# Output of attention computed transposed, two heads on the two halves of PSUM's partitions, and its norm done in three parts

## Chip, cores and metric

The kernel runs on the 8 cores of one Trainium2 chip. Each core takes 128 of the 1,024 tokens and runs the same program on its own part, with no exchange between cores. The metric is the device time of the slowest core, in microseconds (us).

## What is computed

One layer of an encoder. The tokens are normalised, projected once into six parts of 512 columns (B, C, h for a gated convolution, q, k, v for attention over a band of 576 keys in 8 heads of 64), both mixers' outputs are normalised in groups of 64 columns, joined and projected by `w_out` onto the residual, and an MLP with squared ReLU follows.

```python
def group_rms_norm(y, g, group):
    yf = y.reshape(shp[:-1] + (shp[-1] // group, group))
    yf = yf * lax.rsqrt(jnp.mean(yf * yf, axis=-1, keepdims=True) + EPS)
    return yf.reshape(shp) * g

    p = jax.nn.softmax(scores, axis=-1)
    o = jnp.einsum("bnhqk,bnkhd->bnqhd", p, v_band)
...
        y_mix = jnp.concatenate(
            [group_rms_norm(y_conv, conv_out_g[l], CONV_GROUP),
             group_rms_norm(y_attn, attn_out_g[l], HEAD_DIM)], axis=-1)
        x = x + jnp.einsum("bsc,cd->bsd", y_mix, w_out[l])
        xn = rms_norm(x, norm_mlp_g[l])
        hid = jnp.square(jax.nn.relu(jnp.einsum("bsd,df->bsf", xn, w_mlp_in[l])))
        x = x + jnp.einsum("bsf,fd->bsd", hid, w_mlp_out[l])
```

## The kernel before

Every engine has its own program, written out by hand; they meet at semaphores, and each engine runs its list strictly in the order in which it is written. The order of the calls is therefore the schedule.

Weights come in 46 groups of 1 MB (4 tiles of 128x512) and go through SyncE's one DMA queue in the order of use (L350 to L357). Each load waits until the group that had its slot is used up; three extra slots, `raw_more`, lie where scores and probabilities were, so their loads wait for the attention (L351 to L354). For each group ScalarE makes a rounded high part (`high`, L436) and VectorE the remainder (`low`, L649); groups named in `POOL_ONLY` (L68) have their remainder made by GpSimd (L385). A product with a weight tile is three TensorE products: high by high, high by low, low by high (`group`, L902, lines L912 to L914). One row of a group is those three for one of its four tiles, on 512 columns.

Attention works on one head after another. `score_pair` (L994) multiplies the queries and keys of two heads, which lie on the two halves of the partitions; the scores of a pair fill banks 4 to 7 of PSUM. On VectorE `scores` (L776) adds the bias and takes the row's extreme into `prob`, ScalarE's `exps` (L556) makes the exponentials and their sum `esum`, TensorE's `prob_transposes` (L1009) turns `prob` into PSUM, VectorE's `keep_probs` (L785) copies it to `pT`, and `values` (L1020) multiplies it by `V`. `prob` and `pT` have two slots each. In `values` the transposed probabilities (128x128) are the weights that TensorE holds, and 64 columns of `V` stream over them; the output of a head has the tokens on the partitions and 64 columns.

The exponentials are not divided by their sum: the norm of each head swallows the factor, if `EPS` times the squared sum is added to the mean square. The norm runs in two halves of four heads: ScalarE squares (`out_square`, L561), VectorE sums each head's 64 columns and adds the squared sums of exponentials (`out_sum`, L791), ScalarE takes Ln and Exp for a first root (`out_root`, L566), VectorE improves it by one Newton step on four columns and scales the output into `on` (`out_norm`, L804). TensorE then transposes `on` (`transposes`, L928), VectorE multiplies by the gain (`y_gain`, L689), and ScalarE and VectorE split the result into a high and a low part (`y_high`, `y_low`), the left operand of `output` (L1064). `output(a, half, rows)` multiplies the convolution's (a = 0) or attention's (a = 1) four tiles by `w_out`'s columns of one half; the groups are `W_O + 2 * a + half`, which are 12 to 15.

TensorE's order around the change is L1047 to L1095, VectorE's L819 to L872, ScalarE's L574 to L608. Behind it VectorE adds the residual (`h_half`, L844), TensorE transposes `h` (`h_transposes`, L1077), and the MLP follows (L1125 to L1143). Each core's queries sit at the end of the band, so all eight programs do the same work.

## Time and profile before

| | us |
|---|---|
| median of 3 runs | 228.65 (228.39 to 229.12) |
| the profiled execution | 228.72 |
| its span on the slowest core (core 6) | 226.9 |
| spans of the eight cores | 225.5 to 226.9 |
| TensorE busy | 218.1 |
| VectorE busy | 174.2 |
| ScalarE busy | 140.5 |
| GpSimd busy | 28.8 |

The rows come from one execution on the slowest core. A row of the order in time gives the start, the length, the engine, the line, the operation with its output and inputs, the shape and the number of instructions, and in brackets how long the engine was idle before and what released it. PE is TensorE, DVE is VectorE, ACT is ScalarE, POOL is GpSimd, SPq SyncE's queue. A TensorE instruction's length has a tail in which the next one already runs, so the spacing of starts, not the length, is what an instruction costs in a series. In a product's shape, `128*128` is the weights (contraction by columns) and the second shape is what streams over them.

### The profile page before, as it was taken

Reading aid. Unit: us, or ns where it says so; the run is one execution under the profiler, and the core shown is the slowest. Engines: PE = TensorE matmul, PEld = TensorE weight load, DVE = VectorE, ACT = ScalarE, POOL = GpSimd, SP = SyncE. Lnnn points to the kernel's source line nnn. Section 1 sums busy time; section 2 is a strip of 40 time slices with the busy share of each in tenths; the row PEclk is TensorE's granted clock in tenths of the full one; section 3 lists DMA queues with packets and bytes.
Section 4 is the critical chain, followed back from the end, with each engine's and each line's share of the span. In section 5 each row is a group of like instructions: output and inputs, shape, how many; then the busy total and the mean of one; then the engine's idle time right before and its main releaser. Section 6 shows DMA issues by size and latency. Waiting matters only on the chain.

```text
span 226.9 us, 2749 instructions; the slowest of 8 cores (225.5 to 226.9 us)
## 1 busy us (share of the span) xinstructions
PE 218.1 (96%) x1064; PEld 176.0 (78%) x1064; DVE 174.2 (77%) x183; ACT 140.5 (62%) x152; POOL 28.8 (13%) x19
## 2 busy tenths in 40 slices
PE   8798999999999998999999999999999999999993
PEld 8366888767788877888988787888888888888882
DVE  2587677889899824656775799989999999998832
ACT  2564977556981525665435498498878787878600
POOL 1214500000083850002500000000000000000000
PEclk9889999999999999999999999999999999999999
DMA  5999999999997995338788599999999999998002
GB/s 114 286 343 319 334 332 344 331 339 284 313 278 205 271 277 161 116 109 207 230 232 302 211 263 321 321 347 326 344 344 331 339 341 342 348 329 329 7 0 92
DMA packets 11743, 60.48 MB, mean 267 GB/s; under 512 B 1491, under 2 KB 1747, under 8 KB 5714
## 3 DMA queue, kind: packets, MB, share of 16 engines
q1 hardware_dynamic: 11586, 60.30, 83.5%
q8 instruction: 8, 0.13, 0.2%
q14 instruction: 5, 0.04, 0.1%
q10 hardware_dynamic: 144, 0.01, 0.1%
HBM read 59.26 MB, written 0.52 MB: 263 GB/s over the span
## 4 chain that ended last, share of the span: by engine, by line
PE 73%; DVE 13%; DMA 4%; POOL 4%; ACT 2%; issue 1%; SPq 1%; DVEq 0%; POOLq 0%; ACTq 0%
PE ps L912 20%; PE ps L914 20%; PE ps L913 20%; DVE wlo L651 6%; PE ps L1026 4%; POOL t L391 4%; DMA xraw<-x_first 3%; PE ps L1017 2%; PE ps L1005 2%; DVE xlo L642 2%; PE ps L1113 2%; PE ps L936 1%; DVE wlo L646 1%; DMA us<-ext 1%; PE ps L918 1%; PE ps L917 1%
## 5 line engine op out<-in xcount | busy, mean ns | idle before, releaser
L651 DVE TENSOR_TENSOR wlo<-raw,whi 128x2048 fp32r<-128x2048 f32 x36 | 83.0, 2319 | 9.7 <-ACT whi L430 9.2
L430 ACT ACTIVATE whi<-raw 128x2048 fp32r<-128x2048 f32 (+1 forms) x45 | 75.3, 1683 | 12.4 <-PE ps L914 9.6
L912 PE MATMUL ps<-whi,xhi 128*128 128x512 f32 x112 | 45.9, 410 | 3.0 <-DVE wlo L646 1.8
L913 PE MATMUL ps<-whi,xlo 128*128 128x512 f32 x112 | 44.3, 395 | 0.0
L914 PE MATMUL ps<-wlo,xhi 128*128 128x512 f32 x112 | 44.2, 395 | 0.0
L912 PEld LDWEIGHTS ps<-whi,xhi 128*128 128x128 f32 x112 | 21.2, 190 | 11.1 <-issue 2.8
L912 PE MATMUL ps<-whi,hT 128*128 128x512 f32 x64 | 25.3, 395 | 0.4 <-DVE hT L859 0.4
L912 PE MATMUL ps<-whi,hidT 128*128 128x512 f32 x64 | 25.6, 400 | 0.0
L914 PEld LDWEIGHTS ps<-wlo,xhi 128*128 128x128 f32 x112 | 21.4, 191 | 4.7
L913 PE MATMUL ps<-whi,hidT 128*128 128x512 f32 x64 | 24.9, 390 | 0.0
L913 PE MATMUL ps<-whi,hT 128*128 128x512 f32 x64 | 24.9, 389 | 0.0
L913 PEld LDWEIGHTS ps<-whi,xlo 128*128 128x128 f32 x112 | 21.4, 191 | 3.9
L651 DVE TENSOR_TENSOR wlo_more<-raw_more,whi 128x2048 fp32r<-128x2048 f32 x9 | 20.3, 2287 | 1.0 <-ACT whi L430 0.9
L914 PE MATMUL ps<-wlo,hidT 128*128 128x512 f32 x52 | 20.3, 391 | 0.0
L430 ACT ACTIVATE whi<-raw_more 128x2048 fp32r<-128x2048 f32 x9 | 17.1, 1912 | 2.8 <-PE ps L914 2.8
L914 PE MATMUL ps<-wlo,hT 128*128 128x512 f32 x40 | 15.6, 391 | 0.0
L912 PEld LDWEIGHTS ps<-whi,hT 128*128 128x128 f32 x64 | 12.0, 188 | 3.4 <-DVE hT L859 0.8
L913 PEld LDWEIGHTS ps<-whi,hT 128*128 128x128 f32 x64 | 12.0, 188 | 2.4
L913 PEld LDWEIGHTS ps<-whi,hidT 128*128 128x128 f32 x64 | 12.0, 188 | 2.3
L912 PEld LDWEIGHTS ps<-whi,hidT 128*128 128x128 f32 x64 | 12.0, 188 | 2.3
L642 DVE TENSOR_TENSOR xlo<-xraw,xhi 128x512 fp32r<-128x512 f32 (+1 forms) x7 | 9.8, 1399 | 2.9 <-ACT xhi L430 2.7
L558 ACT ACTIVATE prob<-prob,negm 128x640 f32<-128x640 f32 x8 | 6.6, 826 | 8.5 <-DVE negm L781 8.5
(116 smaller groups left out, 295.1 us busy)
## 6 DMA issues: line engine op xcount, KB each, us to landing
raw<-w_all SPq DMA_DIRECT2D x37, 1024.0 KB, 12.3
raw_more<-w_all SPq DMA_DIRECT2D x9, 1024.0 KB, 12.4
bias<-bias SPq DMA_DIRECT2D x8, 320.0 KB, 4.2
raw<-w_first SPq DMA_DIRECT2D x8, 256.0 KB, 7.3
xback<-xtok SPq DMA_DIRECT2D x4, 512.0 KB, 15.6
xraw<-xT SPq DMA_DIRECT2D x3, 512.0 KB, 13.1
xraw<-x_first SPq DMA_DIRECT2D x4, 256.0 KB, 7.2
cprm<-convp SPq DMA_DIRECT2D x1, 1024.0 KB, 10.5
```

Of the source, the lines that this page charges most:

```text
L391: nc.gpsimd.tensor_tensor(o[:, :], a, b, op).then_inc(s[sem], 1)
L430: return act.activation(o, i, ACT.Copy, **kw)
L558: act.activation(prob[:, n % 2], prob[:, n % 2], ACT.Exp, bias=negm[:, n:n + 1], scale=-1.0, accum_out=esum[:, n:n + 1]).then_inc(s["exp_d ...
L642: vec.tensor_tensor(xlo[:, t, k], xraw[:, t, k], xhi[:, t, k].bitcast(F32), ALU.subtract).then_inc(s["x_lo"], 1)
L651: vec.tensor_tensor(low_of(g), raw_of(g), whi[:, g % NHI].bitcast(F32), ALU.subtract).then_inc(s["lo_v"], 1)
L912: mm(o, lhs(0, j), hi_, start=start and j == 0, stop=False)
L913: mm(o, lhs(1, j), hi_, start=False, stop=False)
L914: last = mm(o, lhs(0, j), lo_, start=False, stop=stop and j == GK - 1)
L1005: op = mm(score_at(odd)[:, a], qS[r, q, u], kS[r, k, u, a * SW:(a + 1) * SW], start=(n == 0), stop=(n == 2))
L1017: op = nc.tensor.transpose(psf[:, PT0 + j * P:PT0 + (j + 1) * P], prob[:, n % 2, j * P:(j + 1) * P], ident[:, :])
L1026: op = mm(ps[:, O_BANK[n // HPART], o], pT[:, n % 2, j * P:(j + 1) * P], V[:, NS - 1 - j, n * HD:(n + 1) * HD], start=(j == 0), stop=(j == ...
L1113: op = nc.tensor.transpose(ps[:, HID_BANK[f % 2], t * P:(t + 1) * P], hid2[:, f % 2, t * P:(t + 1) * P], ident[:, :])
```

## The change

`values(u)` now works on a pair of heads. `V`'s 64 columns of a head are the weights and the 128 columns of transposed probabilities stream; the output is transposed, the head's 64 columns on the partitions (even head on 0 to 63, odd head on 64 to 127) and the tokens on the columns. `on`, its transposes and `y_gain` of the attention go. `out_square` squares the transposed output, and `norm_sums`, new on TensorE, sums the squares over each head's 64 partitions by a product with `blocks` (ones in two 64x64 blocks) and adds the squared sums of exponentials by a product of `es2`, spread over 64 columns, with the identity. Ln, Exp and the Newton step run on whole tiles of tokens instead of four columns, and `out_norm` writes output x gain x root straight into the tile that `y_high` reads. The norm has three parts: heads 0 to 3, 4 and 5, 6 and 7. `pT` has a third slot. The rounding remainder of group 14 moves from VectorE to GpSimd. The order on TensorE, VectorE and ScalarE is rewritten: rows of `output` stand between the products of attention.

```diff
-POOL_ONLY = (W_O + 3,)
+POOL_ONLY = (W_O + 2, W_O + 3)
...
+PT_RING = 3
...
-        pT = put("pT", [P, 2, BANDW])
+        pT = put("pT", [P, PT_RING - 1, BANDW])
+        pT_last = put("pT_last", [P, BANDW], F32, cbase + 16 * KB)
...
-        on = put("on", [P, HALF], F32, cbase + 2 * KB)
+        rr0 = put("rr0", [P, HALF], F32, cbase + 2 * KB)
+        rr = put("rr", [P, HALF], F32, cbase + 4 * KB)
+        blocks = put("blocks", [P, P])
...
-        ACC_BANK = (4, 5)
-        O_BANK = (0, 1)
+        ACC_BANK = (1, 4)
+        O_BANK = (0, 0, 5, 3)
+        SUM_BANK = (6, 7, 6)
...
-        HPART = NHEAD // 2
-        Y_TILES = (slice(0, GK), slice(GK, GK + GK // 2), slice(GK + GK // 2, KD))
+        UNITS = (slice(0, 2), slice(2, 3), slice(3, 4))
+        Y_TILES = (slice(0, GK),) + tuple(slice(GK + c.start, GK + c.stop) for c in UNITS)
...
+        def part_cols(a):
+            return slice(UNITS[a].start * P, UNITS[a].stop * P)
+
+        def pT_at(n):
+            return pT[:, n % PT_RING] if n % PT_RING < PT_RING - 1 else pT_last[:, :]
         def part_heads(a):
-            return slice(a * HPART, (a + 1) * HPART)
+            return slice(2 * UNITS[a].start, 2 * UNITS[a].stop)
...
                 elif g == MORE_FROM + NMORE - 1:
-                    sp.wait_ge(s["pv_done"], NHEAD)
+                    sp.wait_ge(s["pv_done"], NPAIR)
...
+            nc.gpsimd.memset(blocks[:, :], 0.0).then_inc(s["blocks_set"], 1)
+            pool.wait_ge(s["blocks_set"], 1)
+            for odd in range(2):
+                nc.gpsimd.memset(blocks[head_rows(odd), head_rows(odd)], 1.0).then_inc(s["blocks_set"], 1)
+            pool.wait_ge(s["blocks_set"], 3)
...
             def out_square(a):
-                act.wait_ge(s["pv_done"], HPART * (a + 1))
-                act.activation(osq[:, a * HALF // 2:(a + 1) * HALF // 2], ps[:, O_BANK[a], 0:HALF // 2], ACT.Square
-                               ).then_inc(s["osq_done"], 1)
+                act.wait_ge(s["pv_done"], UNITS[a].stop)
+                act.activation(osq[:, part_cols(a)], ps[:, O_BANK[UNITS[a].start], part_cols(a)], ACT.Square).then_inc(s["osq_done"], 1)
 
             def out_root(a):
 
-                act.wait_ge(s["es_done"], 2 * a + 2)
-                hs = part_heads(a)
-                act.activation(nsd[:, N_ATTN, hs], es2[:, hs], ACT.Ln, scale=1.0 / HD).then_inc(s["root_done"], 1)
+                act.wait_ge(s["osum_done"], a + 1)
+                r0 = rr0[:, part_cols(a)]
+                act.activation(r0, ps[:, SUM_BANK[a], part_cols(a)], ACT.Ln, scale=1.0 / HD).then_inc(s["root_done"], 1)
                 act.wait_ge(s["root_done"], 2 * a + 1)
-                act.activation(nsd[:, N_ATTN, hs], nsd[:, N_ATTN, hs], ACT.Exp, scale=-0.5).then_inc(s["root_done"], 1)
+                act.activation(r0, r0, ACT.Exp, scale=-0.5).then_inc(s["root_done"], 1)
...
             high(14)
             v_keep(4)
+            exps(4)
+            exps(5)
             high(15)
-            for n in range(4, 6):
-                exps(n)
             out_square(0)
             exps(6)
+            out_root(0)
             exps(7)
-            out_root(0)
             y_high(1)
             out_square(1)
             out_root(1)
+            out_square(2)
+            y_high(2)
+            out_root(2)
             high(16)
-            y_high(2)
+            y_high(3)
             high(17)
...
-                if n >= 2:
-                    dve.wait_ge(s["pv_done"], n - 1)
-                vec.tensor_copy(pT[:, n % 2], psf[:, PT0:PT0 + BANDW]).then_inc(s["pt_read"], 1)
+                if n >= PT_RING:
+                    dve.wait_ge(s["pv_done"], (n - PT_RING) // 2 + 1)
+                vec.tensor_copy(pT_at(n), psf[:, PT0:PT0 + BANDW]).then_inc(s["pt_read"], 1)
             def out_sum(a):
 
                 hs = part_heads(a)
-                dve.wait_ge(s["exp_done"], HPART * (a + 1))
+                dve.wait_ge(s["exp_done"], hs.stop)
                 vec.scalar_tensor_tensor(es2[:, hs], esum[:, hs], HD * EPS, esum[:, hs], ALU.mult, ALU.mult
                                          ).then_inc(s["es_done"], 1)
-                dve.wait_ge(s["osq_done"], a + 1)
-                vec.tensor_reduce(nss[:, N_ATTN, hs], heads(osq[:, a * HALF // 2:(a + 1) * HALF // 2]), AX.X, ALU.add
-                                  ).then_inc(s["oss_done"], 1)
-                dve.wait_ge(s["es_done"], 2 * a + 1)
-                dve.wait_ge(s["oss_done"], a + 1)
-                vec.tensor_tensor(es2[:, hs], es2[:, hs], nss[:, N_ATTN, hs], ALU.add).then_inc(s["es_done"], 1)
             def out_norm(a):
 
-                hs = part_heads(a)
-                r0, r = nsd[:, N_ATTN, hs], nrs[:, N_ATTN, hs]
+                r0, r = rr0[:, part_cols(a)], rr[:, part_cols(a)]
                 dve.wait_ge(s["root_done"], 2 * a + 2)
-                vec.scalar_tensor_tensor(r, es2[:, hs], -0.5 / HD, r0, ALU.mult, ALU.mult).then_inc(s["newton_done"], 1)
+                vec.scalar_tensor_tensor(r, ps[:, SUM_BANK[a], part_cols(a)], -0.5 / HD, r0, ALU.mult, ALU.mult).then_inc(s["newton_done"], 1)
                 dve.wait_ge(s["newton_done"], 3 * a + 1)
                 vec.tensor_tensor(r, r, r0, ALU.mult).then_inc(s["newton_done"], 1)
                 dve.wait_ge(s["newton_done"], 3 * a + 2)
                 vec.scalar_tensor_tensor(r, r, 1.5, r0, ALU.add, ALU.mult).then_inc(s["newton_done"], 1)
                 dve.wait_ge(s["newton_done"], 3 * a + 3)
-                c = slice(a * HALF // 2, (a + 1) * HALF // 2)
-                vec.tensor_tensor(heads(on[:, c]), heads(ps[:, O_BANK[a], 0:HALF // 2]), per_head(r, HPART), ALU.mult
-                                  ).then_inc(s["norm_done"], 1)
+                for i, u in enumerate(range(UNITS[a].start, UNITS[a].stop)):
+                    c = slice(u * P, (u + 1) * P)
+                    op = vec.scalar_tensor_tensor(y_tmp(a + 1)[:, i], ps[:, O_BANK[u], c], pv[:, G_Y + GK + u:G_Y + GK + u + 1],
+                                                  rr[:, c], ALU.mult, ALU.mult)
+                op.then_inc(s["yg_done"], 1)
...
             scores(2)
             scores(3)
-            low(14)
-            for n in range(2, 6):
-                keep_probs(n)
-                scores(n + 2)
+            keep_probs(2)
+            scores(4)
+            keep_probs(3)
+            scores(5)
+            keep_probs(4)
+            scores(6)
+            out_sum(0)
+            keep_probs(5)
+            scores(7)
+            out_norm(0)
             keep_probs(6)
-            out_sum(0)
+            out_sum(1)
+            y_low(1)
             keep_probs(7)
-            out_norm(0)
-            y_gain(1)
-            y_low(1)
-            out_sum(1)
             out_norm(1)
-            y_gain(2)
+            out_sum(2)
             y_low(2)
+            out_norm(2)
+            y_low(3)
             low(16)
...
-            def values(n):
-                pe.wait_ge(s["pt_read"], n + 1)
-                if n == 0:
+            def values(u):
+                pe.wait_ge(s["pt_read"], 2 * u + 2)
+                if u == 0:
                     pe.wait_ge(s["v_done"], NS)
-                o = slice(n % HPART * HD, (n % HPART + 1) * HD)
                 for j in range(NS):
-                    op = mm(ps[:, O_BANK[n // HPART], o], pT[:, n % 2, j * P:(j + 1) * P],
-                            V[:, NS - 1 - j, n * HD:(n + 1) * HD], start=(j == 0), stop=(j == NS - 1))
+                    for odd in range(2):
+                        n = 2 * u + odd
+                        op = mm(ps[head_rows(odd), O_BANK[u], u * P:(u + 1) * P], V[:, NS - 1 - j, n * HD:(n + 1) * HD],
+                                pT_at(n)[:, j * P:(j + 1) * P], start=(j == 0), stop=(j == NS - 1))
                 op.then_inc(s["pv_done"], 1)
+
+            def norm_sums(a):
+
+                pe.wait_ge(s["osq_done"], a + 1)
+                pe.wait_ge(s["es_done"], a + 1)
+                if a == 0:
+                    pe.wait_ge(s["blocks_set"], 3)
+                if a == 2:
+                    pe.wait_ge(s["newton_done"], 1)
+                mm(ps[:, SUM_BANK[a], part_cols(a)], blocks[:, :], osq[:, part_cols(a)], start=True, stop=False)
+                for n in range(part_heads(a).start, part_heads(a).stop):
+                    u, odd = n // 2, n % 2
+                    op = mm(ps[head_rows(odd), SUM_BANK[a], u * P:(u + 1) * P], es2[:, n:n + 1].broadcast_to([P, HD]), ident[:, :],
+                            start=False, stop=(u == UNITS[a].stop - 1))
+                op.then_inc(s["osum_done"], 1)
...
             score_pair(1)
             project_values(4, 0)
+            prob_transposes(2)
             project_values(4, 1)
             score_pair(2)
+            prob_transposes(3)
             values(0)
-            prob_transposes(2)
...
-            values(1)
-            prob_transposes(3)
-            values(2)
-            values(3)
-            prob_transposes(4)
-            score_pair(3)
-            prob_transposes(5)
-            values(4)
-            values(5)
-            prob_transposes(6)
...
             pe.wait_ge(s["y_lo"], 1)
             output(0, 0, range(0, 1))
+            score_pair(3)
+            prob_transposes(4)
+            values(1)
+            prob_transposes(5)
+            output(0, 0, range(1, 2))
+            pe.wait_ge(s["sm_done"], NHEAD)
+            norm_sums(0)
+            prob_transposes(6)
+            values(2)
+            output(0, 0, range(2, 3))
             prob_transposes(7)
-            values(NHEAD - 2)
-            values(NHEAD - 1)
-            transposes(N_ATTN, on[:, 0:HALF // 2])
+            norm_sums(1)
+            used(output(0, 0, range(3, GK)))
+            values(3)
...
-            used(output(0, 0, range(1, GK)))
+            output(0, 1, range(0, 1))
+            norm_sums(2)
+            output(0, 1, range(1, 3))
             pe.wait_ge(s["y_lo"], 2)
             output(1, 0, range(0, 2))
-            output(0, 1, range(0, 1))
-            transposes(N_ATTN + 1, on[:, HALF // 2:HALF])
-            output(0, 1, range(1, 3))
             pe.wait_ge(s["y_lo"], 3)
-            output(1, 0, range(2, GK)).then_inc(s["proj_done"], 1)
+            output(1, 0, range(2, 3))
+            pe.wait_ge(s["y_lo"], 4)
+            output(1, 0, range(3, GK)).then_inc(s["proj_done"], 1)
             used(output(0, 1, range(3, GK)))
             output(1, 1, range(0, 1))
             h_transposes(0)
```

## Rows read from the trace of the kernel before

**Rows 1.** The page: the chain that ended last, by engine.

```profile
PE 73%; DVE 13%; DMA 4%; POOL 4%; ACT 2%; issue 1%; SPq 1%; DVEq 0%; POOLq 0%; ACTq 0%
```

**Rows 2.** Busy by stretch: length, PE, PEld, DVE, ACT, POOL, clock, DMA share, GB/s.

```profile
103.60:131.20 27.60, 27.26 (x192) 23.68 (x192) 18.61 (x39) 13.19 (x23) 4.54 (x1) 1.00 0.78 248
...
137.70:223.50 85.80, 85.78 (x392) 70.62 (x392) 75.89 (x48) 59.88 (x44) 0.00 (x0) 1.00 0.84 286
```

**Rows 3.** Order in time, TensorE's wait before the last transposes, and its releaser.

```profile
115.79 0.82 DVE L789 COPY pT<-ps 128x640 f32<-128x640 f32 x1 [1.11 <-PE ps L1017]
...
116.76 0.74 PE L1017 MATMUL ps<-ident,prob 128*128 128x128 f32 x5 [0.31 <-DVE pT L789]
```

**Rows 4.** Order in time, TensorE: two rows of output.

```profile
125.32 0.40 PE L914 MATMUL ps<-wlo,yT 128*128 128x512 f32 x1
125.75 0.49 PE L912 MATMUL ps<-whi,yT 128*128 128x512 f32 x1
```

**Rows 5.** Instructions of lines L1026 and L1017: length in ns, least/median/most.

```profile
L1026 PE MATMUL ps<-V,pT x80: 222/275/323, 104.7 to 119.5; 128*128 128x64 f32 x80
...
L1017 PE MATMUL ps<-ident,prob x40: 270/273/322, 93.0 to 117.2; 128*128 128x128 f32 x40
```

**Rows 6.** Order in time, TensorE: two heads of the values' product.

```profile
108.18 2.41 PE L1026 MATMUL ps<-V,pT 128*128 128x64 f32 x20
```

**Rows 7.** Order in time, TensorE: a score pair and what follows.

```profile
89.03 1.15 PE L1005 MATMUL ps<-kS,qS 64*128 64x320 f32 x12
...
90.45 0.40 PE L913 MATMUL ps<-whi,xlo 128*128 128x512 f32 x1
```

**Rows 8.** Order in time, TensorE: 34-column products between 128-column ones.

```profile
43.00 0.39 PE L914 MATMUL ps<-wlo,xhi 128*128 128x512 f32 x1
43.23 0.39 PE L917 MATMUL ps<-whi,xext 128*34 128x512 f32 x1
...
43.69 0.39 PE L912 MATMUL ps<-whi,xhi 128*128 128x512 f32 x1
```

**Rows 9.** Order in time, TensorE: transposes of the normalised output.

```profile
119.58 0.39 PE L936 MATMUL ps<-ident,on 128*128 128x128 f32 x2
119.73 0.48 PE L912 MATMUL ps<-whi,yT 128*128 128x512 f32 x1
```

**Rows 10.** Order in time, VectorE: copy, scores, Newton step, scaling, remainder, residual.

```profile
106.64 0.82 DVE L789 COPY pT<-ps 128x640 f32<-128x640 f32 x1 [1.31 <-PE ps L1017]
107.38 0.81 DVE L781 CUSTOM_DVE_ANT_0 prob<-ps,bias 128x640 f32<-128x640 f32 x1
...
118.66 0.16 DVE L813 SCALAR_TENSOR_TENSOR nrs<-nrs,nsd 128x4 f32<-128x4 f32 x1
118.85 0.42 DVE L816 TENSOR_TENSOR on<-ps,nrs 128x256 f32<-128x256 f32 x1
...
125.62 2.29 DVE L651 TENSOR_TENSOR wlo<-raw,whi 128x2048 fp32r<-128x2048 f32 x1
127.82 0.69 DVE L847 TENSOR_TENSOR h<-ps,xown 128x512 f32<-128x512 f32 x1
```

**Rows 11.** Order in time, ScalarE: a square, Ln on four columns, a high part.

```profile
110.81 0.36 ACT L563 ACTIVATE osq<-ps 128x256 f32<-128x256 f32 x1
...
117.31 0.21 ACT L570 ACTIVATE nsd<-es 128x4 f32<-128x4 f32 x1 [1.68 <-DVE es L802]
...
122.40 1.90 ACT L430 ACTIVATE whi<-raw 128x2048 fp32r<-128x2048 f32 x1
```

**Rows 12.** Order in time, GpSimd: its first gain, and its one remainder.

```profile
9.74 1.27 POOL L396 TENSOR_TENSOR xraw<-xraw,pv 128x512 f32<-128x512 f32 x1 [8.26 <-DMA xraw<-x_first]
...
106.31 4.54 POOL L387 TENSOR_TENSOR wlo<-raw,whi 128x2048 fp32r<-128x2048 f32 x1 [23.35 <-ACT whi L430]
```

**Rows 13.** Loads issued (order in time), and busy by stretch (DMA share, GB/s last).

```profile
112.27 7.83 SPq L357 DMA_DIRECT2D raw_more<-w_all  x3
...
128.00:130.00 2.00, 2.00 (x13) 1.57 (x11) 1.24 (x3) 1.80 (x1) 0.00 (x0) 1.00 0.08 33
```

More of the change, by code:

```diff
@@ L167, in build @@
         NORM_BANK = K_BANK + (Q_BANK,)
-        TP_BANK = (4, 5, 4, 5, 4, 5, 7, 6, 7)
+        TP_BANK = (4, 5, 4, 5, 4, 5, 7)
         HT_BANK = (6, 7)
-        ACC_BANK = (4, 5)
-        O_BANK = (0, 1)
+        ACC_BANK = (1, 4)
+        O_BANK = (0, 0, 5, 3)
+        SUM_BANK = (6, 7, 6)
         HID_BANK = (6, 7)
@@ L189, in build @@
         yg_done y_hi y_lo v_done
-        sc_done sm_done exp_done pt_done pt_read pv_done es_done osq_done oss_done root_done newton_done
+        sc_done sm_done exp_done pt_done pt_read pv_done es_done osq_done osum_done root_done newton_done blocks_set
         h_done hss_done ht_done hg_done h_hi h_lo
@@ L932, in transposes @@
                     pe.wait_ge(s["ext_read"], 1)
-                if n == N_ATTN:
-                    pe.wait_ge(s["sm_done"], NHEAD)
                 for t in range(src.shape[1] // P):
@@ L1048, in _ @@
             project_values(4, 0)
+            prob_transposes(2)
             project_values(4, 1)
             score_pair(2)
-            values(0)
-            prob_transposes(2)
-            values(1)
             prob_transposes(3)
-            values(2)
-            values(3)
-            prob_transposes(4)
-            score_pair(3)
-            prob_transposes(5)
-            values(4)
-            values(5)
-            prob_transposes(6)
             def output(a, half, rows):
                 return group(ps[:, ACC_BANK[half]], W_O + 2 * a + half, y_part(a), a == 0, a == 1, rows=rows)
+            values(0)
             pe.wait_ge(s["y_lo"], 1)
             output(0, 0, range(0, 1))
+            score_pair(3)
[8 more added lines that the diff above has]
+            output(0, 0, range(2, 3))
             prob_transposes(7)
-            values(NHEAD - 2)
-            values(NHEAD - 1)
-            transposes(N_ATTN, on[:, 0:HALF // 2])
+            norm_sums(1)
+            used(output(0, 0, range(3, GK)))
+            values(3)
             def h_transposes(a):
```

## Prediction

> **What bounds the kernel now.** I read the chain of work first, then the busy time by stretch, then the instructions of one stretch in order of time. Three quarters of the chain are TensorE's own work [rows 1]. By stretch: between 103.6 and 131.2 us, where the change lies, TensorE is busy for 27.26 of 27.60 us, and from 137.7 us to the end of the MLP for 85.78 of 85.80 us, at the full granted clock [rows 2]. So a microsecond that TensorE gains or loses by its transposes of `h` moves the end by as much, and the sum below is made to that point. In the stretch itself TensorE waits twice: 0.31 us before `prob_transposes(7)` [rows 3], and some 0.20 us where two rows of `output` start 0.43 us apart instead of 0.23 [rows 4].
>
> **The values' product.** One head is five products in the code and ten instructions in the trace (80 for 40 products): TensorE takes each float32 product in two instructions [rows 5]. Twenty of them, that is two heads, last 2.41 us; less the tail of the last (0.17, below) that is 2.24, or 0.112 each; all 80 cost 8.96 us [rows 6]. A shortest instruction on 64 columns lasts 222 ns, and a shortest transpose on 128 columns 270 ns [rows 5]: 48 ns more for 64 columns more, so about 0.10 us of streaming for 128 columns and a fixed tail of some 0.17. After the change the number of products is the same, but 128 columns of probabilities stream over 64 columns of `V`. I price such an instruction at 0.112 again. One after the other, the 80 would cost what they cost now. The gain hangs on whether the even head (output partitions 0 to 63) and the odd head (64 to 127) run at once. No row shows that for two halves of the output. The nearest is `score_pair`, whose two heads stand on two halves of the contraction: twelve products of 320 columns, 0.14 us each at the rate of the rows of 512 (0.23), would need 1.7 us in line; they take 1.19 from 89.03 to the next stage's start (90.45 less one 0.23) with their entry and exit, so they do overlap [rows 7, 8]. I take overlap: of a pair's 20 instructions the first and the last stand alone and the rest go in twos, 11 steps of 0.112 = 1.23 us a pair, 4.93 for four, a gain of 4.03. The other end is no gain.
>
> The recipe is in the Trainium skill, TensorEngine Tiling (Array Packing), When to Use Tiling: with at most 64 columns of the right operand, swap the operands and tile the columns in two, for up to twice the rate. By it the product would cost 4.5 us. The same page (Key Properties) says that a change of the tiling mode drains the engine, which speaks against seven short stays in that mode. The trace shows such a loss at `score_pair` and none at the 34-column products (below); the second rival prices it.
>
> **Around it on TensorE.** Four transposes of `on` go: two from 119.58 to 119.73, so 0.30 for both pairs [rows 9]. `norm_sums` comes: the block product over 512 columns is 4 x 2 instructions per 128 columns, 0.90 us; the sums of the exponentials are 4, 2 and 2 products on half the output, 5 + 3 + 3 steps of 0.112 = 1.23. Together 2.13. Changing between 128 and 64 columns of weights I cost at nothing: the 34-column products of `ext` stand between 128-column ones at the usual 0.23 on entry and exit [rows 8]; the other end is a drain each time (rival). Work in sum: -4.03 - 0.30 + 2.13 = -2.20 us.
>
> **New waits on TensorE.** They come from the order in which VectorE's and TensorE's queues are now tied.
> (a) `keep_probs(3)` writes the slot of `pT` that head 0 used, so it waits for `values(0)`; `scores(5)` is queued behind it, and `score_pair(3)` waits for `scores(5)`. From the product's end: 0.20 to VectorE (the 0.17 of tail and 0.03 to 0.04 from an end to the start that waits for it, as from 118.82 to 118.85), 0.74 from copy to next instruction, 0.81 for the scores [rows 10], 0.15 until TensorE runs again (116.61 to 116.76) [rows 3] = 1.90 us. TensorE has one row of `output` meanwhile, 3 x 0.23 = 0.69 [rows 8]. Wait: 1.21.
> (b) The sums use a bank of the scores, so TensorE waits for `scores(7)`, which stands behind `keep_probs(5)`, which waits for `prob_transposes(5)`. The same 1.90 against one row: 1.21.
> (c) `prob_transposes(7)` waits for `keep_probs(6)`, now queued behind `out_norm(0)`. From the end of `norm_sums(0)`: 0.20; Ln and Exp over 256 columns, 0.36 each like the square of 256, and 0.04 after each [rows 11] = 0.80; three dependent VectorE operations of 256 columns at 0.42 and 0.04 [rows 10] = 1.38; two of 128 columns at 0.29 (an estimate, half-way from 0.16 on 4 columns to 0.42 on 256 [rows 10]), overlapping by 0.08 with each other and with the copy, 0.42; copy 0.82; restart 0.15. That is 3.77 against five transposes (0.55), `values(2)` (1.23) and one row (0.69): 1.30.
> (d) `high(16)` stands before `y_high(3)` on ScalarE, and `low(16)` after `y_low(3)` on VectorE, and `h_half(0)` behind that. From the end of `norm_sums(2)`: 0.20; Ln and Exp on 128 columns, 0.28 each (half-way from 0.21 to 0.36), 0.52 with their gap and overlap; 1.82 for `high(16)` (1.90 less an overlap of 0.08 as on VectorE) [rows 11]; 0.30 and 0.04 for `y_high(3)`; 0.21, 2.20 and 0.69 for `y_low(3)`, `low(16)` and `h_half(0)` [rows 10]; 0.15: 6.13 against eight rows, 5.52. Wait: 0.61.
> Sum 4.33; the two old waits (0.51) lie at other places and go. Net +3.82.
>
> **What costs nothing.** `low(14)` leaves VectorE, which waits 1.31 us for TensorE before the copy that follows [rows 10], for GpSimd, where such a one takes 4.54 us [rows 12]. `high(14)` comes before `high(15)`, behind which GpSimd now starts at 106.31, so the first is done before 111 us; the second, with `high(15)` now after `exps(5)`, by about 117 (112 + 4.54, an estimate). Both are used by `output(1, ...)`, after 124 us. Without that cover the excess over VectorE's 2.29 is 2.3 us. The three fills of `blocks` stand ahead of GpSimd's first gain, which waits 8.26 us for its data [rows 12]. On SyncE the third load of `raw_more` waits for the last product instead of head 7's: issued 120.1 before (112.27 + 7.83), about 123 after, with all later loads behind it. The DMA engines stand nearly idle from 128 to 130 us [rows 13], so two loads move into that hole; without it, 1 us. Neither an earlier `sc_done` nor VectorE's saving releases anything that TensorE lacks.
>
> **The sum.** -2.20 + 3.82 = +1.6 us. The profiled execution took 228.72 us (span 226.9, 1.8 around it), 0.07 above the median of the three runs. 228.72 + 1.6 = 230.3 us. With the small terms (gaps, overlaps, half-way prices) taken 1 us either way: 229.0 to 231.3.
>
> **Rivals.**
> *The halves don't overlap.* For it: no row shows two output halves at once, and a float32 product is two instructions on one half before the other half's turn. Against: `score_pair`. Price: 4.03 back; 16 instead of 11 steps in the sums, 0.56; `values(2)` covers 1.01 more of (c): +3.6, so 233.9 us.
> *Each stay in the 64-column mode drains the engine.* For it: `score_pair` loses 1.19 - 6 x 0.14 = 0.35 us at its edges [rows 7]. Against: the 34-column products lose nothing [rows 8]. Seven stays, one of them under wait (c): 6 x 0.35 = 2.1, so 232.4 us.
> *The other side: the 64-column weights halve the step.* Spacing is nearly the same for 64 and 128 moving columns (0.112 and, 0.55 / 5, 0.11), as if the load of 128 columns of weights set it; if the load alone did, 64 columns would go at 0.056. Place: `values` and the head sums. Four pairs then cost 2.46 (-2.47), the head sums 0.62 (-0.61), and (c) grows by 0.61: -2.5, so 227.8 us. Against it: the 48 ns of rows 5, by which 128 columns stream for about 0.1. It decides from a step below 0.08, where the 1.6 us are gone.
>
> **How the numbers follow.** Forecast 0.47, no overlap 0.23, drains 0.14, half step 0.16. A measurement of this kernel can tell about 0.3% (0.7 us) from no change. Faster takes 0.12 of the half step and 0.01 of the forecast's edge: 0.13. Within 0.3%: 0.04 of the half step and 0.07 of the forecast's low end: 0.11. Slower: the forecast's other 0.39, and both slow rivals: 0.76. The range reaches to the half step and to no overlap, leaving out the far side of each: 227.7 to 234.0. The predicted time is 230.3 us.
>
> **What would show it.** In the changed kernel's trace: pairs of `values` at about 1.23 us (2.24 if they don't overlap, 0.6 at half steps); a gap ahead and behind of 0.1 to 0.2 us where the mode drains; idle TensorE, with VectorE's score or copy as releaser, of about 1.2 us at `score_pair(3)`, 1.2 at `norm_sums(0)`, 1.3 at `prob_transposes(7)` and 0.6 at the transposes of `h`, which start some 1.6 us later than now; no wait on GpSimd's low parts or on loads. The prediction is wrong if these waits are absent or half as long with the product at 1.23, or if the MLP's stretch changes its length.

## The result, and the profile after

The changed kernel takes 234.39 us in the median (234.29 to 234.75), the kernel before on the same chip 228.52: a ratio of 1.0271 (95% interval 1.0249 to 1.0294), 5.9 us slower. The prediction, 230.3 us with a range up to 234.0, had the sign and missed the size. (In some executions of any of these kernels a few cores get a lower granted clock through the MLP; the comparisons leave them out, but all eight executions of the experiment e8 below were of this kind, and four of e9's twelve, as were six of seventeen of the kernel before that ran with e9.)

The busy time of the changed kernel by stretch, columns as in [rows 2]; the last row is the MLP's, moved to where it lies now:

```profile
103.60:131.20 27.60, 22.38 (x176) 16.76 (x175) 16.33 (x33) 11.11 (x23) 7.40 (x2) 0.88 0.60 181
...
116.00:117.00 1.00, 0.29 (x1) 0.29 (x2) 0.66 (x2) 0.00 (x0) 0.00 (x0) 0.50 0.98 295
...
143.50:229.30 85.80, 85.38 (x392) 70.30 (x390) 75.92 (x49) 59.51 (x44) 0.00 (x0) 1.00 0.82 283
```

The MLP is as full as before (the 0.4 us that its row lacks lie behind its last product, at 228.89), and from the transposes of `h` to the end of the span it is 98.5 us, where it was 98.3. So the loss lies in the changed stretch: TensorE is busy for 22.38 of its 27.60 us, where it had 27.26, and the granted clock is 0.88 in the mean, with 0.50 (the 1.2 GHz level) from 116 to 122 us. TensorE's waits from 95 to 150 us name the place (columns: who waited for whom, total us, times, longest):

```profile
PE ps L1056 <- DVE negm L800: 4.4, 1, 4.4
PE ps L1022 <- DVE negm L800: 0.8, 1, 0.8
PE ps L931 <- DVE hT L878: 0.4, 1, 0.4
PE ps L1113 <- DVE h L866: 0.2, 1, 0.2
```

L1056 is `norm_sums(0)`, L1022 the last scores, L1113 the transposes of `h`; the 0.4 at `hT` is there in every kernel here. In order of time on TensorE:

```profile
95.70 1.15 PE L1022 MATMUL ps<-kS,qS 64*128 64x320 f32 x12
...
104.80 1.31 PE L1044 MATMUL ps<-pT,V 128*64 128x128 f32 x20
106.04 0.50 PE L931 MATMUL ps<-whi,yT 128*128 128x512 f32 x1
...
116.71 1.22 PE L1056 MATMUL ps<-osq,blocks 128*128 128x256 f32 x2 [4.38 <-DVE negm L800]
...
118.92 1.33 PE L1034 MATMUL ps<-ident,prob 128*128 128x128 f32 x5
...
134.00 0.66 PE L1113 MATMUL ps<-ident,h 128*128 128x128 f32 x4 [0.17 <-DVE h L866]
```

From `score_pair(1)` to the transposes of `h` it is 38.30 us (95.70 to 134.00). In the kernel before, the same two rows on TensorE are 31.70 us apart:

```profile
96.92 1.15 PE L1005 MATMUL ps<-kS,qS 64*128 64x320 f32 x12
...
128.62 0.60 PE L1081 MATMUL ps<-ident,h 128*128 128x128 f32 x4
```

Over the eight cores the stretch is 37.8 to 38.4 us long, and was 31.7: 6.1 to 6.7 us more. The spans differ by less (232.5 against 226.9 us on the slowest cores), since the slowest core of the kernel before came to `score_pair(1)` 1.2 us later (96.92 against 95.70), ahead of all that was changed. The lengths of this stretch are used below to compare the experiments.

A pair of heads costs 1.24 us (104.80 to 106.04) where [rows 6] had 2.24. What the 4.38 us wait for stands on VectorE:

```profile
110.47 0.81 DVE L800 CUSTOM_DVE_ANT_0 prob<-ps,bias 128x640 f32<-128x640 f32 x1
...
111.21 3.97 DVE L814 SCALAR_TENSOR_TENSOR es<-esum 128x4 f32<-128x4 f32 x1
115.11 0.81 DVE L808 COPY pT_last<-ps 128x640 f32<-128x640 f32 x1
```

and on GpSimd at the same time:

```profile
101.89 4.58 POOL L404 TENSOR_TENSOR wlo<-raw,whi 128x2048 fp32r<-128x2048 f32 x1 [20.43 <-ACT whi L447]
110.63 4.53 POOL L404 TENSOR_TENSOR wlo<-raw,whi 128x2048 fp32r<-128x2048 f32 x1 [4.16 <-ACT whi L447]
```

`out_sum(0)` is one operation on four columns, and it takes 3.97 us. It ends at 115.18, GpSimd's second remainder at 115.16. Behind it are queued `keep_probs(5)` and `scores(7)`, for which `norm_sums(0)` waits. Scores and copies, which read PSUM, have their usual 0.8 us beside a GpSimd remainder (in the kernel before, [rows 10] beside [rows 12]). Theory: an operation of VectorE with both operands in SBUF is held until GpSimd's running one ends; behind the long wait TensorE's clock falls. Rivals: the small operation is late for another reason, the order alone is too slow, or the clock is the larger part.

### The profile page after: what moved, and what is told of

The parts are those of the page before. It is cut to its first block, busy times and chain, and to the rows that moved or that the text cites. A ratio compares the mean times of both kernels' runs of the same rounds, so it can differ in the third digit from the quotient of the medians.

```text
span 232.5 us, 2794 instructions; the slowest of 8 cores (231.8 to 232.5 us)
## 1 busy us (share of the span) xinstructions
PE 218.6 (94%) x1082; PEld 173.8 (75%) x1082; DVE 175.2 (75%) x183; ACT 142.1 (61%) x156; POOL 34.7 (15%) x23
## 4 chain that ended last, share of the span: by engine, by line
PE 81%; DVE 9%; DMA 3%; issue 3%; ACT 2%; SPq 1%; POOL 1%; DVEq 0%; POOLq 0%
PE ps L931 23%; PE ps L933 22%; PE ps L932 22%; DVE wlo L670 3%; DMA xraw<-x_first 3%; PE ps L1034 2%; PE ps L1044 2%; PE ps L1022 2%; DVE wlo L665 2%; PE ps L937 2%; PE ps L936 2%; PE ps L1146 2%; PE ps L953 1%; DVE xlo L661 1%; DVE prob L800 1%
## 5 line engine op out<-in xcount | busy, mean ns | idle before, releaser
L670 DVE TENSOR_TENSOR wlo<-raw,whi 128x2048 fp32r<-128x2048 f32 x35 | 79.7, 2290 | 6.4 <-ACT whi L447 5.8
L932 PE MATMUL ps<-whi,xlo 128*128 128x512 f32 x112 | 43.7, 390 | 0.0
L404 POOL TENSOR_TENSOR wlo<-raw,whi 128x2048 fp32r<-128x2048 f32 x2 | 9.1, 4558 | 24.6 <-ACT whi L447 24.6
L413 POOL TENSOR_TENSOR xraw<-xraw,pv 128x1024 f32<-128x1024 f32 (+1 forms) x5 | 9.3, 1853 | 15.9 <-DMA xraw<-x_first 9.6
```

The costliest lines, as they stand in the source:

```text
L404: nc.gpsimd.tensor_tensor(low_of(g), raw_of(g), whi[:, g % NHI].bitcast(F32), ALU.subtract).then_inc(s["lo_p"], 1)
L413: nc.gpsimd.tensor_tensor(xraw[:, t, k], xraw[:, t, k], per_tile(pv[:, G_MIX + k.start:G_MIX + k.stop], k.stop - k.start), ALU.mult).then_ ...
L670: vec.tensor_tensor(low_of(g), raw_of(g), whi[:, g % NHI].bitcast(F32), ALU.subtract).then_inc(s["lo_v"], 1)
L932: mm(o, lhs(1, j), hi_, start=False, stop=False)
```

## Experiments

**e1.** `out_sum` alone goes to ScalarE, which squares the same four columns:

```diff
-                vec.scalar_tensor_tensor(es2[:, hs], esum[:, hs], HD * EPS, esum[:, hs], ALU.mult, ALU.mult
-                                         ).then_inc(s["es_done"], 1)
...
+                act.activation(es2[:, hs], esum[:, hs], ACT.Square, scale=(HD * EPS) ** 0.5).then_inc(s["es_done"], 1)
```

On ScalarE its three calls stand behind `out_square(0)`, `y_high(1)` and `out_root(1)`.

> The changed kernel, but the small operation of out_sum (squares of the sums of exponentials, 4 or 2 columns) is done by ScalarE (Square with a scale) instead of VectorE, at the same place among the data. In the changed kernel this operation on VectorE lasted 3.97 us (111.21 to 115.18) and ended with GpSimd's remainder of group 15 (110.63 to 115.16); scores(7) stood behind it. Theory A (VectorE's operation, both inputs in SBUF, waits until GpSimd's operation on SBUF ends): VectorE has no such operation in that time, scores(7) comes some 4 us earlier, TensorE's wait before norm_sums(0) falls from 4.4 to about 1 us, its clock doesn't fall, and the time is 229 to 230 us, the sum of my prediction. Rival B (the wait comes from something else that scores(7) needs, the bias of head 7 or the copy before it): the wait stays over 4 us and the time at 234.4 us.

Measured: 229.96 us against 228.28, a ratio of 1.0074 (1.0048 to 1.0101). Of the 5.9 us, 4.2 are gone. TensorE's waits:

```profile
PE ps L1055 <- DVE negm L808: 1.0, 1, 1.0
PE ps L1033 <- DVE pT L816: 0.9, 1, 0.9
PE ps L1021 <- DVE negm L808: 0.8, 1, 0.8
...
PE ps L1112 <- DVE h L865: 0.2, 1, 0.2
```

In order of time on ScalarE, then TensorE:

```profile
111.97 0.20 ACT L585 ACTIVATE es<-esum 128x4 f32<-128x4 f32 x1
...
114.00 0.70 PE L1055 MATMUL ps<-osq,blocks 128*128 128x256 f32 x2 [0.96 <-DVE negm L808]
...
115.22 0.77 PE L1033 MATMUL ps<-ident,prob 128*128 128x128 f32 x5
```

ScalarE's 0.20 us lie in the middle of GpSimd's second remainder (111.34 to 115.89) and are not held. The wait falls from 4.38 to 0.96 us, and the clock stays at 1.0. Now all four predicted waits are there: (a) 0.84, (b) 0.96, (c) 0.94, (d) 0.18. The stretch from `score_pair(1)` to the transposes of `h` is 33.47 us, 1.8 over the kernel before.

**e2.** The operation stays on VectorE, but `high(15)` returns ahead of `exps(4)`, so that GpSimd is done before it:

```diff
+            high(15)
             exps(4)
             exps(5)
-            high(15)
```

> The changed kernel with high(15) ahead of exps(4) and exps(5) on ScalarE, as before the change, and nothing else: VectorE keeps out_sum. Theory A: GpSimd's remainder of group 15 follows that of group 14 and ends at about 111.1 us, before out_sum(0) starts at 111.2, so the long operation is back at 0.15 us on most cores; exps(4) is 0.6 us later. Time 229.3 to 230.5 us. Rival B (GpSimd has no part in it): unchanged, 234.4 us.

Measured: 230.95 us, a ratio of 1.0113 (1.0059 to 1.0167). GpSimd and VectorE in order of time:

```profile
103.65 9.12 POOL L404 TENSOR_TENSOR wlo<-raw,whi 128x2048 fp32r<-128x2048 f32 x2 [20.42 <-ACT whi L447]
...
112.97 0.16 DVE L814 SCALAR_TENSOR_TENSOR es<-esum 128x4 f32<-128x4 f32 x1
```

GpSimd ends at 112.77, 0.20 us ahead of the operation, which takes 0.16 again. The operation itself is as it was, so the collision, and not the operation, costs the time. The stretch is 33.46 us, as in e1; the median lies 0.45 over the expected range, and in the profiled execution the slowest core was late already at `score_pair(1)` (97.46, where the other cores had 95.18 to 96.58).

**e3.** The changed kernel with products of the identity, into columns nothing reads, in the long wait:

```diff
+NFILL = 19
...
+            pe.wait_ge(s["osq_done"], 1)
+            for _ in range(NFILL):
+                mm(ps[:, O_BANK[0], 2 * P:3 * P], ident[:, :], ident[:, :], start=True, stop=True)
             pe.wait_ge(s["sm_done"], NHEAD)
```

> The changed kernel with 19 products of the identity with itself (128 columns, into unused columns of a bank that nobody reads then) ahead of the wait for the last scores: about 4.2 us of work for TensorE where it sat idle for 4.38 us. The wait itself stays. Theory C (the idle 4.4 us make the granted clock fall, and the half clock makes norm_sums(0), prob_transposes(6) and values(2) last 5.5 instead of about 2.8 us): the clock stays at 1.00, these three take 2.7 to 3.0 us, part of that is given back by the wait of prob_transposes(7) for the copy behind out_norm(0), so 232.3 to 233.2 us. Rival D (these three are long for their own reasons, the clock has no part): 234.4 us or a little more.

Measured: 233.39 us, a ratio of 1.0234 (1.0195 to 1.0274), a little over the expected range. In order of time:

```profile
112.73 3.98 DVE L815 SCALAR_TENSOR_TENSOR es<-esum 128x4 f32<-128x4 f32 x1
113.69 4.41 PE L1102 MATMUL ps<-ident 128*128 128x128 f32 x38
```

and the stretch behind it:

```profile
118.00:122.00 4.00, 3.85 (x39) 2.80 (x38) 1.64 (x6) 1.61 (x4) 0.00 (x0) 1.00 0.43 176
```

The operation is held as before, to 0.01 us behind the end of GpSimd's remainder (112.15 to 116.70); the clock stays at 1.00, and only 1.0 us comes back. The ratio's interval overlaps that of the changed kernel, so the time alone would not show this; the stretch does, 36.9 us on all eight cores against 37.8 to 38.4, which is 0.9 to 1.5. The fall of the clock costs no more than that: at 0.50 the slow products hid wait (c) on the slowest core, which is 0.9 again in e3.

**e4.** The cause alone, in the kernel before: one such operation (its result is overwritten later) in GpSimd's only window:

```diff
                 keep_probs(n)
                 scores(n + 2)
+                if n == 2:
+                    vec.scalar_tensor_tensor(es2[:, 4:8], nss[:, N_CONV, 4:8], HD * EPS, nss[:, N_CONV, 4:8], ALU.mult, ALU.mult)
```

> The kernel before, with one more operation on VectorE behind scores(4): two inputs of 4 columns in SBUF, the output a tile that is written again before it is read. It falls into GpSimd's remainder of group 15 (106.3 to 110.9 us). Theory A: it lasts until GpSimd's operation ends, some 2.7 us instead of 0.15; keep_probs(3) and TensorE behind it come 2.3 to 2.6 us later, time 230.5 to 231.2 us. Rival B: 0.15 us, time 228.5 to 228.8 us.

Measured: 232.98 us, a ratio of 1.0207 (1.0170 to 1.0244).

```profile
105.06 4.52 POOL L387 TENSOR_TENSOR wlo<-raw,whi 128x2048 fp32r<-128x2048 f32 x1 [23.62 <-ACT whi L430]
106.86 2.75 DVE L833 SCALAR_TENSOR_TENSOR es<-nss 128x4 f32<-128x4 f32 x1
...
110.40 2.17 PE L1028 MATMUL ps<-V,pT 128*128 128x64 f32 x10 [2.24 <-DVE pT L789]
```

Held again until GpSimd ends (109.61 and 109.58). Four columns cost the old kernel 2%, more than the expected 230.5 to 231.2 us, since behind the wait of 2.24 us the clock fell to 0.50 on seven of the eight cores. On core 2 it stayed at 1.00, and there the stretch is 34.10 us, 2.4 over the kernel before: the collision alone costs what was expected. On the other cores it is 35.5 to 37.1.

**e5.** The same place, one operand instead of two: `vec.tensor_reduce(es2[:, 4:8], <8 columns of nss in pairs>, AX.X, ALU.add)`.

> The kernel before with one small VectorE operation put where e4 put its own, in the stretch in which GpSimd makes a remainder; this one reads one block of SBUF (a sum over two columns at a time, 4 results) where e4's read two operands from SBUF. Theory (an operation with two operands in SBUF is held until GpSimd's running instruction ends, one with a single operand isn't): the operation takes 0.1 to 0.25 us, the transposes behind it wait no more than before, and the time is that of the kernel before within 0.4% (227.9 to 229.2 us). Rival (any operation of VectorE that touches SBUF alone is held there): the operation takes 2 to 4 us, and the time is 231 to 234 us as with e4 (232.98).

Measured: 228.16 us against 228.04, a ratio of 0.999 (0.9968 to 1.0012).

```profile
105.75 4.54 POOL L387 TENSOR_TENSOR wlo<-raw,whi 128x2048 fp32r<-128x2048 f32 x1 [23.39 <-ACT whi L430]
...
107.55 0.16 DVE L833 TENSOR_REDUCE es<-nss 128x4 f32<-128x8 f32 x1
```

It runs through, 2.6 us ahead of GpSimd's end (107.71 and 110.29). e4's operation and this one differ in kind as well as in operands. But the trace of the kernel before, near its start, shows the hold for another kind, a subtraction of two tiles in SBUF: 2.89 us beside a GpSimd operation that ends at 27.13, and 1.22 where GpSimd is idle.

```profile
25.23 1.90 POOL L396 TENSOR_TENSOR xraw<-xraw,pv 128x1024 f32<-128x1024 f32 x1 [1.04 <-DMA xraw<-xT]
25.32 2.89 DVE L642 TENSOR_TENSOR xlo<-xraw,xhi 128x1024 fp32r<-128x1024 f32 x1 [0.82 <-ACT xhi L430]
...
29.89 1.22 DVE L642 TENSOR_TENSOR xlo<-xraw,xhi 128x1024 fp32r<-128x1024 f32 x1
```

On core 1 of that execution even a one-column `scalar_tensor_tensor` (`gqk`, L717) took 1.85 us in place of 0.15 and ended within 0.02 us of GpSimd's end. So it is the second operand from SBUF that is held.

**e6.** On e1, the even head's five products ahead of the odd head's, instead of in turn:

```diff
-                for j in range(NS):
-                    for odd in range(2):
+                for odd in range(2):
+                    for j in range(NS):
```

> As e1, but the values' product makes the five products of the even head and then the five of the odd head, instead of taking the two heads in turn. Theory (products on the two halves of the columns run beside each other only where they stand next to each other): a pair of heads goes from 1.24 us to about 2.2 us (20 instructions by 0.109 us), 1.0 us more for each of four pairs, of which the third is taken out of the wait of 0.9 us behind it: 232.4 to 234.0 us. Rival (the short product owes its length to the form of its operands alone, and the halves don't overlap): the pair stays at 1.2 to 1.3 us and the time at e1's 229.96, 229.3 to 230.6 us.

Measured: 232.03 us, a ratio of 1.0163 (1.0120 to 1.0207), 2.1 over e1.

```profile
105.53 2.02 PE L1043 MATMUL ps<-pT,V 128*64 128x128 f32 x20
107.47 0.50 PE L930 MATMUL ps<-whi,yT 128*128 128x512 f32 x1
```

A pair takes 1.94 us, not 1.24: the overlap is real. It is 0.3 under the expected 2.2 (and the time 0.4 under its range), since the odd head starts 0.71 us after the even one, while three of the even head's ten instructions are still to come (read at the pair from 111.04). Four pairs at +0.70, less the 0.7 that wait (c) shrinks by (0.9 to 0.2), make the 2.1.

**e7.** On e1, `scores(5)` ahead of `keep_probs(3)` on VectorE (two lines exchanged).

> As e1, with VectorE's scores(5) ahead of keep_probs(3), so that the last scores don't wait for the copy behind values(0). Theory (the wait of 0.84 us ahead of the last scores is a cost of the order alone): that wait goes, the two later ones of 0.96 and 0.94 us stay, and the time is e1's less 0.8: 228.7 to 229.6 us. Rival (the wait moves to the transposes behind, which need that copy): 229.6 to 230.4 us.

Measured: 229.53 us against 228.04, a ratio of 1.0044 (1.0019 to 1.0070), by the ratios 0.7 less than e1. The waits that are left:

```profile
PE ps L1055 <- DVE negm L808: 1.0, 1, 1.0
PE ps L1033 <- DVE pT L816: 0.9, 1, 0.9
```

Wait (a) is gone and came back nowhere.

**e8.** On e7, the order of (b) and (c) too (the orders in short):

```diff
-VectorE     keep_probs(5), scores(7), out_norm(0), keep_probs(6), y_low(1), keep_probs(7)
+VectorE     scores(7), keep_probs(5), keep_probs(6), out_norm(0), keep_probs(7), y_low(1)
-ScalarE     exps(6), out_root(0), exps(7)
+ScalarE     exps(6), exps(7), out_root(0)
-TensorE     output(0, 0, range(1, 2)) ahead of norm_sums(0)
+TensorE     output(0, 0, range(1, 3)) ahead of norm_sums(0)
```

> As e7, and also: scores(7) ahead of keep_probs(5), keep_probs(6) ahead of out_norm(0) and keep_probs(7) ahead of the remainder of the output's first part on VectorE; exps(7) ahead of out_root(0) on ScalarE; the third row of the first output product ahead of norm_sums(0) on TensorE. Theory (the change's less work on TensorE is there, and only waits of the order hide it): TensorE's waits of 0.84, 0.96 and 0.94 us go, e1's 229.96 less 2.7 is 227.2, with up to 0.6 of new small waits 226.8 to 227.9 us, faster than the kernel before. Rival (VectorE's longer norm is late wherever it stands, so the waits come back ahead of another product): 228.3 to 229.6 us.

Measured: 243.44 us (a ratio of 1.0648, 1.0589 to 1.0706). First TensorE on a core that kept the full clock, then two stretches of one that did not:

```profile
117.80 0.49 PE L1055 MATMUL ps<-osq,blocks 128*128 128x128 f32 x2 [1.58 <-ACT osq L580]
```

```profile
120.00:122.00 2.00, 2.00 (x17) 1.63 (x14) 0.10 (x1) 0.43 (x2) 0.00 (x0) 0.50 0.00 0
130.00:132.00 2.00, 2.00 (x9) 1.69 (x8) 1.40 (x4) 1.95 (x4) 0.00 (x0) 0.81 1.04 209
```

A new wait: `out_square(1)` stands behind `y_high(1)` on ScalarE, which waits for all of `out_norm(0)`. In the profiled execution four of the eight cores are at 0.81 from about 128 us to the end and span 240.0 to 241.1 us; the other four span 226.5 to 228.3. The wait of 1.58 us is there on all eight, and behind it the clock falls to 0.50 on cores 1, 2 and 5. It does not decide on the 0.81: cores 3 and 4 have that without a fall to 0.50, and core 1 is back at 1.00 after one. Why the clock stays at 0.81 is not settled, and the time says nothing on the order.

**e9.** On e8, `out_sum(1)` and `out_square(1)` ahead of `y_high(1)`.

> As e8, with out_square(1) ahead of y_high(1) on ScalarE, so that the second norm's sums don't wait for the whole norm of the first part. Theory (e8's wait of 1.58 us ahead of norm_sums(1) is what cost its undisturbed cores the gain, and TensorE's pause there is what its low granted clock follows): that wait goes, values(3) waits some 0.35 us for keep_probs(7), norm_sums(0) still 0.4; every core keeps a clock near 1.0, the cores' spans are about 1.4 us under those of e8's undisturbed cores (226.5 to 228.3), and the time is 227.0 to 228.3 us, a little under the kernel before. Rival (the low clock comes from the denser work and not from the pause): some cores stay near 0.91 and at 240 us or more as in e8. Rival (the sum of the work on TensorE isn't smaller after all): all clocks at 1.0 and 228.5 to 229.5 us.

Measured: 228.75 us, a ratio of 0.9975 (0.9945 to 1.0005): level with the kernel before, where a little less was expected. The 1.58 us are gone; 0.92 are left ahead of `norm_sums(0)`, and their cause is new, on VectorE:

```profile
112.81 0.82 DVE L808 CUSTOM_DVE_ANT_0 prob<-ps,bias 128x640 f32<-128x640 f32 x1 [1.76 <-DMA bias<-bias]
```

`scores(7)` no longer waits for the order but for its bias block, queued on SyncE behind a weight block that ScalarE reads only at 129.67, 17 us later. The two late steps had hidden each other.

**e10.** On e9, that load one place earlier:

```diff
-                if g == W_V + 1 + NRAW:
+                if g == W_V + NRAW:
                     load_bias(NHEAD - 1)
```

> As e9, with the last bias block loaded one place earlier on SyncE, ahead of a weight block of 1 MB that isn't needed for another 18 us. Theory (scores(7), and with it norm_sums(0), waits no longer for VectorE's order but for this load, which lands at 112.8 us in e9 behind that weight block): scores(7) starts about 1.4 us earlier, TensorE's wait of 0.92 us ahead of norm_sums(0) goes, e9's 0.9975 of the kernel before becomes 0.991 to 0.995, some 1.0 us less than e9 and 1 to 2 us under the kernel before. Rival (the load lands as late as before, or another step is just as late): the ratio stays at 0.996 to 1.000.

Measured: 226.75 us against 228.28, a ratio of 0.9924 (0.9892 to 0.9956): 1.5 us under the kernel before, 7.6 under the change as it was. TensorE in order of time, from `score_pair(1)` to the transposes of `h`:

```profile
95.66 1.14 PE L1021 MATMUL ps<-kS,qS 64*128 64x320 f32 x12
...
104.07 0.77 PE L1033 MATMUL ps<-ident,prob 128*128 128x128 f32 x5
104.76 1.31 PE L1043 MATMUL ps<-pT,V 128*64 128x128 f32 x20
106.01 0.50 PE L930 MATMUL ps<-whi,yT 128*128 128x512 f32 x1
...
106.91 1.14 PE L1021 MATMUL ps<-kS,qS 64*128 64x320 f32 x12
...
111.92 0.59 PE L1055 MATMUL ps<-osq,blocks 128*128 128x256 f32 x2
...
113.04 0.76 PE L1033 MATMUL ps<-ident,prob 128*128 128x128 f32 x5
...
115.58 0.39 PE L1055 MATMUL ps<-osq,blocks 128*128 128x128 f32 x2
...
116.26 0.50 PE L930 MATMUL ps<-whi,yT 128*128 128x512 f32 x1
...
119.38 0.38 PE L1055 MATMUL ps<-osq,blocks 128*128 128x128 f32 x2
...
120.06 0.50 PE L930 MATMUL ps<-whi,yT 128*128 128x512 f32 x1
...
125.98 0.66 PE L1111 MATMUL ps<-ident,h 128*128 128x128 f32 x4 [0.18 <-DVE h L865]
```

## Why the prediction was wrong

**The sum's place: right.** From the transposes of `h` on the kernel kept its length, so what was lost up to them was lost at the end.

**The values' product: right.** Four pairs cost 4.98 us at the 1.24 to 1.25 seen, against 4.93; the halves overlap (e6). The rival without overlap, 233.9 us, lies nearest to the measured time, but by accident. The step is 0.109, so the rival of the half step falls too.

**Work in sum: the sign right, the size half.** e10, without the long waits, shows it: 30.32 us from `score_pair(1)` to the transposes of `h`, 30.14 without its wait, against 31.70 less the old 0.51 = 31.19. That is -1.05, not -2.20. The transposes of `on` are as priced. `norm_sums` takes 1.12 + 0.68 + 0.68 = 2.48, 0.35 over its 2.13. The other 0.8 is in the step "Changing between 128 and 64 columns of weights I cost at nothing", and in more, shorter pieces of `output`: five transposes ahead of a 64-column product take 0.69 (104.07 to 104.76) where the sum had 0.55, and a row by itself takes 0.90 (106.01 to 106.91) where it had 0.69. The rival's drain of 0.35 a stay is too much: 0.8 over seven stays is 0.1 each, as an estimate.

**Waits (a), (c), (d): right in mechanism, each some 0.2 to 0.3 us too long.** The idle times in brackets begin behind the tail of the last product (0.17), while the sum counted from the start that the next product would have had. With the tail, e1's 0.84, 0.94 and 0.18 are 1.01, 1.11 and 0.35, against 1.21, 1.30 and 0.61.

**Wait (b): the step that failed.** Its chain was right (`scores(7)` behind `keep_probs(5)`), and it is 0.96 us, 1.13 with the tail, against 1.21 once `out_sum(0)` is elsewhere. But the chain left out `out_sum(0)`, queued just ahead, and "What costs nothing" moved GpSimd's second remainder to "about 117" by asking only who needs its result, not what VectorE runs beside it. In the kernel before, GpSimd's one remainder ends at 110.85 [rows 12], when only scores and copies from PSUM stand beside it. What was put at 1.21 was 4.38 (4.55 with the tail): shown by e1, e2, e4 and e5. The hold could have been read in the kernel before, in the rows of its first 30 us that stand under e5.

**The clock: not in the sum.** 1.0 us by e3, with what it hides taken off. The sum had no term for it; its longest wait was 1.30 us.

**The sum again.** e1 lies 1.7 us over the kernel before, next to the predicted 1.6, but by two errors that happen to cancel: work 1.1 less favourable, waits 0.9 less costly. In e1 it is -1.1 of work and +2.9 of waits (the four with their tails 3.6, less 0.7 for the two old ones, counted in the same way). The collision adds 3.4 (4.38 less 0.96) and the clock 1.0: 6.2 in all, 5.9 measured.

**Loads: held, barely.** No product waited for a load in the changed kernel, but the last bias block would have been next (e9, e10).

## What to carry to other kernels

When GpSimd work is moved or delayed, look at every VectorE operation that may fall beside it, however small: in the rows shown here, one with two operands in SBUF that started beside a running GpSimd instruction stood still until that ended, and all that was queued behind it stood too. Move such an operation to ScalarE, give it a PSUM operand, or shift the GpSimd instruction. And when a change saves work on the bounding engine yet loses time, list its waits and take them away one by one: here the saving, 1.5 us in the end, was only to be had after one operation had moved to another engine, three changes of order and an earlier load.

## What the runs showed of the hardware

A four-column operation that takes 0.15 to 0.16 us alone took 3.97, 3.98 and 2.75 us beside a GpSimd subtraction (the changed kernel, e3, e4; alike on all eight cores), and ended 0.01 to 0.03 us after it each time. A reduction with one operand (0.16), copies from PSUM (0.81), scores with one operand in PSUM (0.81) and ScalarE (0.20) ran beside it unhindered. The Trainium skill, SBUF — State Buffer, Who interferes with whom, has this as a rule: an instruction of VectorE with two inputs from SBUF contends with one of GpSimd that reads SBUF, and the later one waits until the first is done; with at most one such input, and outside VectorE's two-port modes, it doesn't, and ScalarE never waits. The rows named here agree with it.

After a wait of 4.38 us on all eight cores, after one of 2.24 on seven (e4) and after one of 1.58 on three (e8), TensorE's granted clock went to 0.50 (1.2 GHz) for some microseconds; the same series at 1.00 behind shorter waits is half as long. In the changed kernel `norm_sums(0)` and the transposes behind it started 2.21 us apart (116.71 to 118.92), in e1 1.22 (114.00 to 115.22). Filling the wait with products kept the clock up (e3).

Two column halves overlap best where their products alternate: 1.24 us a pair in turn, 1.94 one head after the other.
